# Decoder layer: the order of VectorE's work around the convolution and the first chunk, the norms' layout, the routing, the last expert tile and the final norm

### What is the reference?

```python
h = rms_norm(x, mix_norm_pre) * (1 + scale1) + shift1
dq, dk, dv, iq, ik, iw, gq, gk, gv, gz, gb, ga, gate_a, gate_b = split(h @ w_in)
# sparse attention: indexer scores; each query keeps its n_keep = 128 best keys (s <= t)
score = einsum('bqh,bqhs->bqs', wi, relu(einsum('bqhd,bsd->bqhs', qi, ki))) * idx_scale
sel = top_k(score, n_keep)
# gated delta rule, 8 heads of 64, chunks of 64
qkv = silu(causal_conv(concat([gq, gk, gv]), conv_w))
qg, kg = l2_normalize(q), l2_normalize(k)       # over each head's 64 channels, eps 1e-6
gc = cumsum(g); decay = exp(gc[i] - gc[j]) for i >= j
lmat = strictly_lower((kb @ k.T) * decay)
sol = triangular_solve(I + lmat, rhs)           # then a scan over the chunks
merged = sigmoid(gate_a) * y_a + sigmoid(gate_b) * y_b
x = x + gate1 * rms_norm(merged @ w_out, mix_norm_post)
# channel mixer: top-1 of 4 groups, top-2 of its 4 experts, SwiGLU experts 1024 -> 256 -> 1024
y = sum over the two chosen experts of gate * (silu(h @ w_eg) * (h @ w_eu)) @ w_ed
x = x + gate2 * rms_norm(y, ffn_norm_post)
```

### What does the change do?

It does the following.

- Top-k: 23 of the 48 rounds run beside the convolution tiles 4 to 11, nine between the first chunk's key and query products, and the rest in the steps, two in each of the first two and one in each later one. The raw convolution tiles move out of the buffer that the rounds work in.
- Norms: the sums of squares of four tiles are made into one bank, 32 partitions for each tile, so that one square root and one reciprocal serve four tiles; a product with a constant matrix spreads the inverse norms over the heads' channels, and VectorE multiplies by that straight from PSUM.
- First chunk: its decays, key and query products on TensorE come among the transposes and the z products; ScalarE and GpSimd take their parts earlier as well.
- Routing: a one-hot choice takes three operations and starts from the difference to the maximum; the shares are worked out after the operands of the rank product; two scans over 16 values take the place of multiplications by a 16x16 triangle with reductions.
- Experts: the last tile has its own copy of its down weights, and its activations are turned between the two halves of the down product of the tile before.
- Final norm: GpSimd multiplies by the weight in three of four blocks (VectorE in the last one), VectorE then multiplies by the inverse norm and adds the residual in one operation; the square root's table is loaded ahead, and the last block is stored in two halves.

```diff
 def norms_at(m):
-    return [m - 3, m - 2] if m in (3, 5, 7, 9) else []
+
+    return {6: [0, 1], 7: [2, 3], 10: [4, 5], 11: [6, 7]}.get(m, [])
+
+
+def inverse_norms_at(m):
+
+    return {5: 0, 9: 1}.get(m)
 
...
+
+def rounds_beside_conv(m):
+
+    return {4: 3, 5: 1, 6: 4, 7: 4, 8: 4, 9: 1, 10: 3, 11: 3}.get(m, 0)
+
+
+def rounds_in_step(n):
+
+    return 2 if n < 2 else 1
...
-        plan += [(("norm", n), "a") for n in norms_at(m)]
-    plan += [(("z", 0), "a"), (("gc",), "v")] + [(("rbias",), "v")]
-    plan += [(("ktok", t), "a") for t in range(TB)]
+        plan += [(("norm", n), "v") for n in norms_at(m)]
+    pair = lambda nm, c, who="v": [((nm, c, g), who) for g in range(2)]
+    plan += [(("z", 0), "a"), (("gc",), "v")] + [(("rbias",), "v")] + pair("gcb", 0)
+    plan += [(("ktok", t), "a") for t in range(TB)] + pair("kk", 0)
     plan.append((("z", 1), "a"))
-    plan += [(("vtok", t), "a") for t in range(TB)]
+    plan += [(("vtok", t), "a") for t in range(TB)] + pair("qk", 0)
     plan += [(("z", t), "a") for t in (2, 3)]
-
-    pair = lambda nm, c, who="v": [((nm, c, g), who) for g in range(2)]
-    plan += pair("gcb", 0) + pair("kk", 0) + pair("qk", 0) + pair("first", 0, "a")
+    plan += pair("first", 0, "a")
...
         DN_ODD = [GATE[:, 0:2, :].rearrange("p a n -> p (a n)"), g1p[:, :]]
+        DN_LAST = [ARf[:, 0:1024], ARf[:, 1024:2048]]
...
+        NORMS = [Xf[:, 2048 + 512 * k:2560 + 512 * k] for k in range(2)]
+        SQUARES = [Xf[:, at:at + 512] for at in (1024, 1536, 3072, 3584)]
+
         def conv_raw(m):
-            return IW[:, (m % 2) * 516:(m % 2) * 516 + 515]
+            return XNf[:, 2048 + (m % 2) * 516:2563 + (m % 2) * 516]
...
-            for t in range(TB):
+            for t in range(TB - 1):
                 sp.wait_ge(s["post_norm"], t + 1)
                 sp.dma_start(out[t * P:(t + 1) * P, :], YY[:, t, 0]).then_inc(s["out_done"], 16)
-            sp.wait_ge(s["out_done"], 16 * TB)
+            for u in range(2):
+                sp.wait_ge(s["post_norm"], TB + u)
+                sp.dma_start(out[(TB - 1) * P:TB * P, 512 * u:512 * u + 512], YY[:, TB - 1, 0, 512 * u:512 * u + 512])\
+                  .then_inc(s["out_done"], 16)
+            sp.wait_ge(s["out_done"], 16 * (TB + 1))
...
-            def decayed_keys(c):
+            def gated_decays(c):
                 for g in range(2):
-                    E1, E2 = heads(now("E1", c, g)), heads(now("E2", c, g))
+                    E2 = heads(now("E2", c, g))
                     pool.wait_ge(s["decay_set"], 4 * c + g + 1)
                     pool.tensor_tensor(E2, E2, scal("beta", c, g).unsqueeze(2).to_broadcast([P, 4, P]), ALU.mult)\
                         .then_inc(s["beta_in"], 1)
+
+            def decayed_keys(c):
                 for g in range(2):
                     E1 = heads(now("E1", c, g))
...
-            pool.wait_ge(s["tok_set"], 8)
-            pool.wait_ge(s["beg_set"], 2)
-            decayed_keys(0)
+            pool.wait_ge(s["beg_set"], 1)
+            gated_decays(0)
             first_inverse(0)
             level_mask(0, 1)
             level_mask(0, 2)
+            pool.wait_ge(s["tok_set"], 8)
+            decayed_keys(0)
             value_rows(0)
...
+            for t in range(TB - 1):
+                pool.wait_ge(s["y_sum"], t + 1)
+                pool.tensor_tensor(YY[:, t, 1], YY[:, t, 0], g2p[:, :], ALU.mult).then_inc(s["y_weighted"], 1)
...
-                for n in norms_at(m):
+                if 1 <= m <= 8:
+                    n = m - 1
                     act.wait_ge(s["conv_set"], n + 1)
-                    if n >= 2:
-                        product_ready(act, ("norm", n - 2))
-                    act.activation(Xf[:, 1024 + (n % 2) * 512:1536 + (n % 2) * 512], C[:, n, :], ACT.Square)\
+                    if n == 4:
+                        act.wait_ge(s["norm_summed"], 4)
+                    act.activation(SQUARES[n % 4], C[:, n, :], ACT.Square)\
                         .then_inc(s["square_set"], 1)
                 for n in (2 * m, 2 * m + 1):
                     relu(n)
-                for n in norms_at(m):
-                    name = ("norm", n)
-                    product_ready(act, name)
-                    if n >= 2:
-                        act.wait_ge(s["normed"], n - 1)
-                    took(name, act.activation(Xf[:, 2048 + (n % 2) * 512:2560 + (n % 2) * 512], bank(name), ACT.Sqrt,
-                                              bias=col[:, K_EPS:K_EPS + 1]))
+                k = inverse_norms_at(m)
+                if k is not None:
+                    act.wait_ge(s["norm_summed"], 4 * (k + 1))
+                    act.activation(NORMS[k], ps[BANKS][:, :], ACT.Sqrt, bias=col[:, K_EPS:K_EPS + 1])\
+                        .then_inc(s["norm_root"], 1)
...
+            decays(0, "E2")
+            decays(0, "E1")
...
-            decays(0, "E2")
-            decays(0, "E1")
...
-                act.copy(DN_ODD[0], BIG[:, bass.ds(at, 1024)]).then_inc(down_copied, 1)
-                act.copy(DN_ODD[1], BIG[:, bass.ds(at + 1024, 1024)]).then_inc(down_copied, 1)
+                dst = DN_ODD if j < TILES - 1 else DN_LAST
+                act.copy(dst[0], BIG[:, bass.ds(at, 1024)]).then_inc(down_copied, 1)
+                act.copy(dst[1], BIG[:, bass.ds(at + 1024, 1024)]).then_inc(down_copied, 1)
...
-                if j >= 1:
+                if 1 <= j < TILES - 1:
                     evacuate_out(j - 1, 1 - slot)
                     copy_down(j)
+                if j == TILES - 2:
+                    act.wait_ge(gu_done, TILES - 1)
+                    copy_down(TILES - 1)
             act_back_step(TILES - 1, (TILES - 1) % 2)
+            evacuate_out(TILES - 2, (TILES - 2) % 2)
             evacuate_out(TILES - 1, (TILES - 1) % 2)
+            act.activation(sv(12)[:, 0:1], col[:, K_EPS:K_EPS + 1], ACT.Sqrt)
...
             def normalize(m):
-                dve.wait_ge(scalar_took, TURN[("norm", m)][1])
-                r = Xf[:, 2048 + (m % 2) * 512:2560 + (m % 2) * 512]
-                link(dve.reciprocal(r, r))
-                dve.scalar_tensor_tensor(C[:, m, :], C[:, m, :], DH ** -0.5 if m < 4 else 1.0, r, ALU.mult, ALU.mult)\
-                   .then_inc(s["normed"], 1)
+                name = ("norm", m)
+                product_ready(dve, name)
+                took(name, dve.scalar_tensor_tensor(C[:, m, :], C[:, m, :], DH ** -0.5 if m < 4 else 1.0, bank(name),
+                                                    ALU.mult, ALU.mult))
+
+            def topk_round(b, r):
+                src = scores(IS, b) if r == 0 else scores(IW, b)
+                link(dve.max(out=st[:, 24:32], in_=src))
+                link(dve.match_replace(out=scores(IW, b), in_to_replace=st[:, 24:32], in_values=src, imm_value=FAR))
+                if r == NKEEP // 8 - 1:
+                    link(dve.tensor_tensor(scores(IW, b), scores(IW, b), scores(IS, b), ALU.is_equal))
+                    link(dve.tensor_scalar(scores(IW, b), scores(IW, b), NEG, None, ALU.mult))
+            rounds = [(b, r) for b in range(1, TB) for r in range(NKEEP // 8)]
+            turn = 0
 
...
@@ -1215,8 +1259,15 @@
                     link(ins) if j < 3 else ins.then_inc(s["conv_sum"], 1)
                 for n in (2 * m, 2 * m + 1):
                     index_head(n)
+                k = inverse_norms_at(m)
+                if k is not None:
+                    dve.wait_ge(s["norm_root"], k + 1)
+                    dve.reciprocal(NORMS[k], NORMS[k]).then_inc(s["norm_inverse"], 1)
                 for n in norms_at(m):
                     normalize(n)
+                for _ in range(rounds_beside_conv(m)):
+                    topk_round(*rounds[turn])
+                    turn += 1
             own(("adac", 9))
             link(dve.scalar_tensor_tensor(acol[:, 1, :], mod[:, 24:32], 1.0, cols[:, R_PRE2:R_PRE2 + KD],
...
                               ALU.mult).then_inc(s["router_set"], 1)
 
 
-            dve.wait_ge(s["egc_set"], 1)
             dve.wait_ge(s["beg_set"], 1)
-            dve.scalar_tensor_tensor(GSC["nbgc"], GSC["beta"], -1.0, GSC["egc"], ALU.mult, ALU.mult)\
-               .then_inc(s["beg_set"], 1)
-
-
-            def topk_round(b, r):
-                src = scores(IS, b) if r == 0 else scores(IW, b)
-                link(dve.max(out=st[:, 24:32], in_=src))
-                link(dve.match_replace(out=scores(IW, b), in_to_replace=st[:, 24:32], in_values=src, imm_value=FAR))
...
-            dve.wait_ge(s["normed"], 8)
-            turn = 0
-            while turn < 24:
-                topk_round(*rounds[turn])
-                turn += 1
+
 
...
@@ -1374,6 +1408,12 @@
                 link(dve.memset(G[g]["LOW"][64:P], 0.0))
             decay_exponents(0)
             key_products(0)
+            dve.wait_ge(s["egc_set"], 1)
+            dve.scalar_tensor_tensor(GSC["nbgc"], GSC["beta"], -1.0, GSC["egc"], ALU.mult, ALU.mult)\
```

(222 more changed lines are left out.)

16 lines of the change are left out of this document (2 added, 14 removed).

### What does the profiler show before the change?

One profiled execution on the slowest core, in us unless ns is written; L12 is line 12 of the kernel. 1 busy time (PEld: TensorE's weight loads), 2 busy tenths in 40 slices (PEclk: granted clock), 3 DMA queues, 4 the chain that ended last, 5 costly groups with the idle time before them and its releaser, 6 DMA issues.

```text
span 1036.1 us, 15330 instructions
## 1 busy us (share of the span) xinstructions
PE 899.9 (87%) x5861; PEld 451.8 (44%) x5861; DVE 493.0 (48%) x1034; ACT 334.1 (32%) x659; POOL 151.0 (15%) x147
## 2 busy tenths in 40 slices
PE   1899999999997698997989799999993799999960
PEld 0544444443344465565666444444543233333320
DVE  2266646377869576774524430011326334443415
ACT  4233313335441245341453500000330244443432
POOL 0011101000000641411611000000000233333210
PEclk9999999999999799898999899999995799999995
DMA  9987562321100000002000424225504489999206
GB/s 279 327 297 240 176 202 78 126 81 41 41 1 1 2 2 2 2 3 82 3 1 2 162 83 163 81 82 189 170 27 183 136 294 314 315 308 314 75 29 247
DMA packets 92542, 133.67 MB, mean 129 GB/s; under 512 B 9268, under 2 KB 66860, under 8 KB 91960
## 3 DMA queue, kind: packets, MB, share of 16 engines
q1 hardware_dynamic: 84608, 122.84, 34.8%
q0 software_dynamic: 4608, 8.40, 2.3%
q10 hardware_dynamic: 3256, 1.47, 0.6%
HBM read 128.49 MB, written 12.58 MB: 136 GB/s over the span
## 4 chain that ended last, share of the span: by engine, by line
PE 75%; DVE 12%; issue 4%; DMA 3%; ACT 3%; SPq 2%; POOL 1%; ACTq 0%; DVEq 0%; POOLq 0%; PEldq 0%
PE ps L1687 71%; DVE IW L1253 2%; DVE st L1252 2%; SPq L511 2%; PE ps L2113 1%; PE ps L1862 1%; DMA BIG<-in_w_ada 1%; PE ps L1696 1%; DMA BIG<-in_w_in 1%; DVE BIG L1274 1%; PE ps L2135 1%; DVE BIG L1656 1%; DVE BIG L1657 0%; DMA BIG<-token_rows 0%; DMA XN<-xs_rows,order 0%
## 5 line engine op out<-in xcount | busy, mean ns | idle before, releaser
L1687 PE MATMUL ps<-HT,BIG 128*128 128x512 f32 (+1 forms) x656 | 306.0, 608 | 4.2 <-DMA BIG<-in_w_in 3.0
L1687 PE MATMUL ps<-BIG,HT 128*64 (+1 forms) x832 | 227.8, 602 | 7.6 <-ACT HT L1023 3.5
L1687 PE MATMUL ps<-BIG 64*64 64x64 f32 (+9 forms) x1328 | 181.3, 335 | 25.7 <-DVE BIG L1576 7.7
L1687 PEld LDWEIGHTS ps<-HT,BIG 128*128 128x128 f32 (+1 forms) x656 | 118.3, 190 | 144.9 <-issue 136.4
L1687 PEld LDWEIGHTS ps<-BIG,HT 128*64 128x64 f32 (+1 forms) x832 | 77.9, 147 | 141.2 <-issue 141.2
L1687 PEld LDWEIGHTS ps<-BIG 64*64 64x64 f32 (+3 forms) x1328 | 93.3, 155 | 105.8 <-issue 89.9
L721 POOL DMA_INDIRECT XN<-xs_rows,order x16 | 18.4, 1151 | 315.0 <-DVEq L1603 245.3
L1108 DVE SCALAR_TENSOR_TENSOR IW<-BIG,ccol,IW 128x256 f32<-128x256 f32 x112 | 57.0, 509 | 4.0
L1432 DVE TENSOR_TENSOR BIG<-BIG,ps 128x512 f32<-128x512 f32 x16 | 11.0, 687 | 94.0 <-PE ps L1687 94.0
L731 POOL DMA_INDIRECT token_rows<-XN,home x16 | 41.4, 2588 | 76.7 <-DVE XN L1629 39.5
L1687 PEld LDWEIGHTS ps<-X,BIG 64*64 64x64 f32 x992 | 35.4, 146 | 25.0 <-issue 15.8
(11 more groups left out here) (306 smaller groups left out, 1041.7 us busy)
## 6 DMA issues: line engine op xcount, KB each, us to landing
BIG<-in_w_ada SPq DMA_DIRECT2D x24, 1024.0 KB, 6.2
BIG<-in_w_in SPq DMA_DIRECT2D x12, 2048.0 KB, 8.9
BIG<-in_w_expert_gate SPq DMA_DIRECT2D x16, 1024.0 KB, 5.7
BIG<-in_w_expert_up SPq DMA_DIRECT2D x16, 1024.0 KB, 9.3
BIG<-in_w_expert_down SPq DMA_DIRECT2D x16, 1024.0 KB, 7.4
BIG<-in_w_out SPq DMA_DIRECT2D x2, 2048.0 KB, 8.1
BIG<-token_rows SPq DMA_DIRECT2D x4, 1024.0 KB, 7.9
X<-in_x SPq DMA_DIRECT2D x2, 1024.0 KB, 10.1
```

The source lines that it names most:

```text
L1687: return pe.matmul(o, a, b, start=first, stop=last)
```

### What were the times without the change?

| | before |
| --- | --- |
| median of 3 runs | 1038.52 us (1035.87 to 1040.92) |
| the profiled execution: its own time, its span | 1037.97 us, 1036.1 us |
| TensorE busy | 899.9 us (87%) |
| VectorE busy | 493.0 us (48%) |
| ScalarE busy | 334.1 us (32%) |
| GpSimd busy | 151.0 us (15%) |
| mean granted clock of TensorE | 0.945 |
| TensorE busy, clock, in 320 to 360 us (first chunk) | 24.87 us, 0.79 |
| TensorE busy, clock, in 760 to 800 us (routing) | 22.18 us, 0.69 |
| TensorE busy, clock, from 1000 us on (last tile, final norm) | 3.65 us, 0.66 |

### Faster or slower?

Faster: a run takes 1.6% less time than it did.

The changed kernel takes 1023.4 us, median of four runs (1019.66 to 1024.95), against 1038.43 us before in the same comparison. The ratio is 0.9842, with a 95% interval of 0.9814 to 0.9871: it is 1.6% faster, about 15 us. The profiled execution is the fastest of the four, 1019.66 us with a span of 1017.9 us, so its trace shows 18.2 us less than the span of 1036.1 us before. In a later comparison one execution of the kernel before took 4127.57 us; it is left out of the median given there.

A forecast was written before the change was run, and what follows sets the result against it. TensorE was taken to bound the kernel, so its idle stretches count; 14 (front stretch) + 2.8 (routing) + 2.5 (last tile) + 4.2 (final norm) + 1 (steps) = 24.5 us, so 1014 us, between 1006 and 1025.

The forecast's parts named there:

- the clock behind a wait: First chunk: about 2 us gained because matmuls behind the old 14.61 us pause ran slowly; nothing for other waits.
- the final norm: End of kernel: VectorE's chain of twelve wide operations loses three and one square-root table load leaves the path, 4.2 us.
- the new wait: Behind the first z product: TensorE waits for gate factors that come later, a loss of 4 us.
- shorter stalls: Front stretch: TensorE stalls that the long reciprocals caused give 3 us back.
- added matmuls: Front stretch: the added norm matmuls on TensorE cost 1.5 us.
- the forecast 14 us in this stretch: Front stretch, through the first chunk: a total gain of about 14 us.
- the small terms: Routing, 2.8 us less, and the last tile of the experts, 2.5 us less.
- Routing: Routing: small scans 1.4 us, share operations hidden behind the rank product 1 us, fewer choice operations 0.4 us; together 2.8 us.
- The last tile: Experts' last tile: 2.5 of the 3.45 us wait go; the product still waits for the previous tile's banks.
- the steps: Delta rule's steps: fewer top-k rounds give 1 us.

### Why the direction was right and the size was not

The forecast was 1014 us, a gain of 24.5 us; the measured time was 1023.4 us, a gain of 15 us, inside the range of 1006 to 1025 us but near its slow end. The terms that missed by most, the clock behind a wait and the final norm, both missed to the slow side.

**The main cause of the gain: VectorE's work no longer stands between TensorE and the first chunk of the delta rule.** Before, TensorE stood still for 14.61 us until the first masked matrix came, as VectorE ran 24 top-k rounds ahead of the first chunk's decays; after, TensorE has a pause of 0.30 us there. The stretch from the indexer's first product to the first chunk's first gate product became 10.7 us shorter. Three parts of the change carry it together. With the old norms put back, which cost VectorE 20 us more, the kernel took 1034.5 us: room for the rounds came from having two reciprocals of 128x512 instead of eight. With the first chunk's matmuls behind the z products again and nine rounds between its key and query products it took 1036.2 us; with the same order but the nine rounds ahead of the decays, 1027.9 us. By these medians 8.2 us belong to keeping rounds out of the chain, and 4.5 us to the earlier order of the matmuls. The traces of the stretch give 4.3 and 10.8 us instead (164.1, 159.8 and 148.9 us), so that with the late order the stretch is as long as before the change (159.6 us). Both have a share; how large each is stays open.

**Right: the new wait.** The forecast gave 4 us of waiting for the gate factors, because VectorE got more to do beside the last convolution tiles and there was no slack. The trace shows 4.91 us, against 0.29 before, 4.6 us more. Up to the point from which TensorE waits for them the stretch became 2.3 us shorter (103.8 us from the first indexer product, against 106.1), where the forecast had 3 us from shorter stalls less 1.5 us for added matmuls.

**Missed: what follows that wait.** The forecast for the first chunk had no term for the clock behind the new wait, though it had one of 2 us behind the old one. After the wait of 4.91 us the next 16 matmuls took 3.58 us instead of 1.94, and the 48 of the decays 3.64 instead of 2.08, which is the 1.2 GHz level in place of 2.4 (the granted clock is 0.50 from 301 to 310 us, and 1.00 from 300 to 320 us before): 3.2 us more. Of the forecast 14 us in this stretch 10.7 came, and this is the difference. With four rounds moved out of the way the wait fell to 0.50 us and the kernel took 1013.2 us; of the 3.2 us 1.6 came back, as the 48 matmuls of the decays ran slowly all the same. The Trainium skill, "TensorE: Matmul & The Clock Gate", section "Part 1: The HAM clock gate (the "warmup" mystery)", says that the throttled state is the default and that activity releases it. By that rule a wait can cost a slow stretch behind it as well; the two groups of matmuls in the changed kernel agree, with 7.2 us for what took 4.0 before. Behind the 0.29 us wait before the change the 16 matmuls ran at full speed.

**Wrong: the final norm, the largest miss.** The forecast was 4.2 us less, by counting three wide operations of 1.2 to 1.3 us out of VectorE's chain. It became 1.3 us longer (21.31 against 20.05 us from the first row sum to the end), a miss of 5.5 us. The step that failed is that work moved to GpSimd is off VectorE's chain: while GpSimd multiplies for 2.35 us, VectorE's operation does not advance, and it ends 1.08 us after GpSimd does, so 1.29 us became 3.40. With the multiplications put back on VectorE the fused operation took 1.28 us, and this last stretch 18.84 us. That is shorter than before, with as many wide operations, because the first multiplication fits into VectorE's wait for the second block of rows (1.24 us before) and the square root's table, whose load of 1.28 us stood behind the first row sum and left VectorE waiting for 0.36 us, is loaded ahead. The Trainium skill, "SBUF — State Buffer", section "SBUF: two separate sides", calls the port pair that the two engines share an "exclusive lock", not a split of bandwidth, taken for a whole instruction, by VectorE when an operation reads two inputs from SBUF. By that rule VectorE waits for all of the rest of GpSimd's instruction, and the trace agrees: 3.40 us with GpSimd's 2.35 us beside it, 1.28 us without.

**Right: the small terms.** Routing was forecast at 2.8 us less and became 3.0 us shorter; in the five kernels with one part undone or moved the same stretch took 26.9 to 27.3 us, against 30.0 before. The last tile was forecast at 2.5 us less, and the experts' stretch became 1.8 us shorter: its wait fell from 3.45 to 1.08 us, which is the wait for the banks that the forecast named.

**Not settled: the steps.** One top-k round instead of two in a step was put at 1 us; the trace shows 5.2 us less. But the same steps took 224.5 us in the changed kernel, and 222.0, 226.1, 227.2, 228.5 and 229.0 us in five kernels that left them alone, against 229.7 in the one trace of before. On average of the six that is 3.5 us less. TensorE stood idle in them for 19.8 us before, 19.1 us in the changed kernel and 16.8 to 18.7 us in the other five, so 0.8 to 3.0 us of gain show as idle time. The rest goes with the clock, which was 0.97 in the two shortest and 0.94 in the two longest, and is scatter. The profiled execution had a mean granted clock of 0.951 and the other three 0.945 to 0.947; this luck may be why its span is 18.2 us shorter and the median only 15 us.

The sum with these corrections: 10.7 + 3.5 + 3.0 + 1.8 - 1.3 = 17.7 us, or 16.5 us with the 1.2 us by which the two stretches without a change took longer, next to 15 us between the medians. The 1.5 us that are left I can't assign: the four runs of the changed kernel alone spread over 5.3 us.

### What carries over to other kernels?

Ask of work moved to another engine which resources the two share: here GpSimd took nothing off VectorE's chain while both worked on 128x1024 tiles in SBUF, though a sum with one input in PSUM was not held (0.69 us either way). A profile shows it as an operation whose duration grows from one row to the next with the same shape. When filler work is spread, leave it out in front of whatever the bottleneck engine waits for next, and put it where the engine that does it idles; a short wait of TensorE costs its own length and can cost a slow stretch behind it. When an undone part gives back a gain, look at which wait brought it back before calling the part its cause: here much of it belonged to rounds that had moved with it, 8.2 of 12.7 us by the medians and 4.3 of 15.1 us by the traces of the stretch. Where medians and traces differ so much, the parts have no size yet.

### What did the runs show of the hardware that was not expected?

- VectorE's operation ended 1.08 us after GpSimd's, whether it was the sum (1.23 us alone) or the fused operation (1.29 us alone): nearly its whole length came after.
- A fall of the clock doesn't need a long wait: with four rounds moved away and a wait of only 0.50 us ahead, the 16 matmuls of 20 columns ran at full speed (1.94 us) and the 48 behind them at the lower clock (3.59 us, 2.08 before).
- The same instructions of the steps took between 222.0 and 229.0 us in six kernels that share them, with mean granted clocks of 0.97 and 0.94.
- A scan over 16 values takes 0.19 us, little more than the 0.17 us of an addition of 16 values beside it.
- Beside GpSimd's multiplications a 128x512 operation of VectorE with one input in PSUM took 0.69 us, as without them.
